# Reordering the three products of a split matmul inside each unit of eight weight tiles

### What does this kernel compute?

```python
hn = modulated_rms_norm(h, sh1, sc1)
proj = hn @ w_in[l]                                   # 2048 -> 5664
...
mixed = jnp.concatenate([attn_out, dn_out], axis=-1) @ w_out[l]
h = h + gt1[:, None, :] * mixed
hn = modulated_rms_norm(h, sh2, sc2)
u = dwconv_centred(hn @ w_up[l], w_ffn_conv[l]) + b_ffn_conv[l]
u_gate, u_val = jnp.split(u, 2, axis=-1)
h = h + gt2[:, None, :] * ((jax.nn.silu(u_gate) * u_val) @ w_down[l])
return rms_norm(h) * final_norm
```

### Which lines change?

A common helper `products` replaces the three loops. Within a unit it goes first through all high-by-high products, then through those with the activations' low halves, and then through those with the weights' low halves. It waits for `hi_made` ahead of the first product and for `lo_made` ahead of the first product with low weights. The waits for single activation tiles (`ready`) stand at the high-by-high products and still ask for the low halves of the tile. Where a unit is cut into pieces, a piece has as many products as before.

```diff
--- before.py
+++ after.py
@@ -1266,33 +1266,30 @@
         def _(pe):
             M, TR = pe.matmul, pe.transpose
 
-            def out_part(g, q, slot, ks):
-
-                if ks[0] == 0:
-                    pe.wait_ge(lo_made.sem, 2 * q + slot + 1)
-                for k in ks:
-                    t = OUT_TILES[g][k]
-                    M(pw[slot][:], w_hi[slot][:, k, :], act_hi[:, t, :], start=k == 0, stop=False)
-                    M(pw[slot][:], w_hi[slot][:, k, :], act_lo[:, t, :], start=False, stop=False)
-                    ins = M(pw[slot][:], w_lo[slot][:, k, :], act_hi[:, t, :], start=False, stop=k == UK - 1)
-                if ks[-1] == UK - 1:
-                    ins.then_inc(unit_used.sem, 1)
-
-            def part(q, slot, ks, bank, n_k=UK, k0=None, hi=act_hi, lo=act_lo, ready=None):
-
-                k0 = slot * UK if k0 is None else k0
-                ks = range(n_k) if ks is None else ks
-                if ks[0] == 0:
-                    pe.wait_ge(lo_made.sem, 2 * q + slot + 1)
-                for k in ks:
-                    if ready:
-                        pe.wait_ge(*ready(k0 + k))
-                    first, last = slot == 0 and k == 0, slot == 1 and k == n_k - 1
-                    M(bank, w_hi[slot][:, k, :], hi[:, k0 + k, :], start=first, stop=False)
-                    M(bank, w_hi[slot][:, k, :], lo[:, k0 + k, :], start=False, stop=False)
-                    ins = M(bank, w_lo[slot][:, k, :], hi[:, k0 + k, :], start=False, stop=last)
+            def products(bank, q, slot, ks, n_k, hi, lo, begin=True, end=True, ready=None):
+
+                for i in range(3 * ks[0], 3 * ks[-1] + 3):
+                    kind, k = divmod(i, n_k)
+                    if i == 0:
+                        pe.wait_ge(hi_made.sem, 2 * q + slot + 1)
+                    if kind == 0 and ready:
+                        pe.wait_ge(*ready(k))
+                    if kind == 2 and k == 0:
+                        pe.wait_ge(lo_made.sem, 2 * q + slot + 1)
+                    w, t = (w_hi, hi) if kind == 0 else (w_hi, lo) if kind == 1 else (w_lo, hi)
+                    ins = M(bank, w[slot][:, k, :], t(k), start=begin and i == 0, stop=end and i == 3 * n_k - 1)
                 if ks[-1] == n_k - 1:
                     ins.then_inc(unit_used.sem, 1)
+
+            def out_part(g, q, slot, ks):
+
+                products(pw[slot][:], q, slot, ks, UK, lambda k: act_hi[:, OUT_TILES[g][k], :], lambda k: act_lo[:, OUT_TILES[g][k], :])
+
+            def part(q, slot, ks, bank, n_k=UK, k0=None, hi=act_hi, lo=act_lo, ready=None):
+
+                k0 = slot * UK if k0 is None else k0
+                products(bank, q, slot, range(n_k) if ks is None else ks, n_k, lambda k: hi[:, k0 + k, :], lambda k: lo[:, k0 + k, :],
+                         begin=slot == 0, end=slot == 1, ready=ready and (lambda k: ready(k0 + k)))
 
             def stream(h, a, b):
 
@@ -1360,16 +1357,10 @@
 
             def kv_part(t, half, ready=None):
 
-                pe.wait_ge(lo_made.sem, 4 * half + t + 1)
-                s = t % 2
-                for k in range(UK):
-                    a = UK * half + k
-                    if ready:
-                        pe.wait_ge(*ready(a))
-                    M(kv_bank[t], w_hi[s][:, k, :], act_hi[:, a, :], start=a == 0, stop=False)
-                    M(kv_bank[t], w_hi[s][:, k, :], act_lo[:, a, :], start=False, stop=False)
-                    ins = M(kv_bank[t], w_lo[s][:, k, :], act_hi[:, a, :], start=False, stop=a == KT - 1)
-                ins.then_inc(unit_used.sem, 1)
+                u = 4 * half + t
+                products(kv_bank[t], u // 2, t % 2, range(UK), UK, lambda k: act_hi[:, UK * half + k, :],
+                         lambda k: act_lo[:, UK * half + k, :], begin=half == 0, end=half == 1,
+                         ready=ready and (lambda k: ready(UK * half + k)))
 
             for t in range(4):
                 kv_part(t, 0, ready=(lambda k: hn_lo.after(0, k + 1)) if t == 0 else None)
```

More of the change, by code:

```diff
@@ L1267, in _ @@
             M, TR = pe.matmul, pe.transpose
-            def out_part(g, q, slot, ks):
-                if ks[0] == 0:
-                    pe.wait_ge(lo_made.sem, 2 * q + slot + 1)
-                for k in ks:
-                    t = OUT_TILES[g][k]
-                    M(pw[slot][:], w_hi[slot][:, k, :], act_hi[:, t, :], start=k == 0, stop=False)
-                    M(pw[slot][:], w_hi[slot][:, k, :], act_lo[:, t, :], start=False, stop=False)
-                    ins = M(pw[slot][:], w_lo[slot][:, k, :], act_hi[:, t, :], start=False, stop=k == UK - 1)
-                if ks[-1] == UK - 1:
-                    ins.then_inc(unit_used.sem, 1)
+            def products(bank, q, slot, ks, n_k, hi, lo, begin=True, end=True, ready=None):
[9 more added lines that the diff above has]
+                    ins = M(bank, w[slot][:, k, :], t(k), start=begin and i == 0, stop=end and i == 3 * n_k - 1)
+                if ks[-1] == n_k - 1:
+                    ins.then_inc(unit_used.sem, 1)
@@ L1294, in part @@
-                if ks[-1] == n_k - 1:
-                    ins.then_inc(unit_used.sem, 1)
+                products(bank, q, slot, range(n_k) if ks is None else ks, n_k, lambda k: hi[:, k0 + k, :], lambda k: lo[:, k0 + k, :],
+                         begin=slot == 0, end=slot == 1, ready=ready and (lambda k: ready(k0 + k)))
             def stream(h, a, b):
```

### What does the profiler show before the change?

How to read it: one execution, slowest core, us unless ns; L and a number is a source line. 1 busy time by engine, 2 the same in 40 slices (tenths; PEclk the granted TensorE clock), 3 DMA queues, 4 the chain that set the end, 5 groups by cost and what they waited for, 6 DMA issues and landing times.

```text
span 2986.7 us, 37260 instructions
## 1 busy us (share of the span) xinstructions
PE 2782.3 (93%) x13062; PEld 2226.1 (75%) x13062; DVE 1588.9 (53%) x1966; ACT 1046.7 (35%) x1281; POOL 224.0 (7%) x270
## 2 busy tenths in 40 slices
PE   1699999899999999899889999999999999999997
PEld 1477867677676768587668888888788887888876
DVE  5847575757576665634454444444434444444454
ACT  4234142423324141514344432443324342222234
POOL 2201211202020211011000000000000000000000
PEclk9699999999998999899999999999999999999998
DMA  9834333324141423114323333333333333333333
GB/s 335 276 113 138 123 99 100 118 72 135 60 149 56 126 73 110 36 50 118 86 73 95 96 89 96 99 97 93 89 100 98 93 96 91 100 93 97 92 92 119
DMA packets 436238, 318.85 MB, mean 107 GB/s; under 512 B 12598, under 2 KB 408545, under 8 KB 435553
## 3 DMA queue, kind: packets, MB, share of 16 engines
q1 hardware_dynamic: 406192, 212.31, 24.5%
q0 software_dynamic: 28928, 104.87, 10.5%
q10 hardware_dynamic: 1073, 1.06, 0.1%
HBM read 314.01 MB, written 4.19 MB: 107 GB/s over the span
## 4 chain that ended last, share of the span: by engine, by line
PE 56%; DVE 2%; ACT 1%; issue 0%; POOL 0%; DVEq 0%; ACTq 0%
PE pw L1291 16%; PE pw L1293 16%; PE pw L1292 16%; PE pw L1275 2%; PE pw L1276 2%; PE pw L1277 2%; DVE hn L1192 0%; DVE w_lo L833 0%; DVE act_lo L1186 0%; PE pd L1545 0%; DVE act_lo L968 0%; PE pd L1532 0%; PE pd L1312 0%; PE pd L1585 0%; PE pd L1610 0%
## 5 line engine op out<-in xcount | busy, mean ns | idle before, releaser
L1291 PE MATMUL pw<-act_hi,w_hi 128*128 128x512 f32 x2048 | 835.9, 408 | 27.9 <-DVE w_lo L833 15.4
L833 DVE TENSOR_TENSOR w_lo<-raw,w_hi 128x1024 fp32r<-128x1024 f32 x426 | 532.2, 1250 | 508.4 <-ACT w_hi L509 506.7
L1293 PE MATMUL pw<-act_hi,w_lo 128*128 128x512 f32 x2048 | 801.2, 391 | 0.0
L1292 PE MATMUL pw<-act_lo,w_hi 128*128 128x512 f32 x2048 | 800.8, 391 | 0.0
L509 ACT ACTIVATE w_hi<-raw 128x1024 fp32r<-128x1024 f32 x426 | 450.4, 1058 | 532.3 <-PE pw L1293 444.6
L1291 PEld LDWEIGHTS pw<-act_hi,w_hi 128*128 128x128 f32 x2048 | 386.7, 189 | 130.2 <-issue 26.0
L1293 PEld LDWEIGHTS pw<-act_hi,w_lo 128*128 128x128 f32 x2048 | 386.1, 189 | 83.2
L1292 PEld LDWEIGHTS pw<-act_lo,w_hi 128*128 128x128 f32 x2048 | 387.0, 189 | 79.4 <-issue 7.9
L1291 PE MATMUL pw<-mh_hi,w_hi 128*128 128x512 f32 x704 | 280.9, 399 | 1.1 <-DVE w_lo L833 1.1
L1293 PE MATMUL pw<-mh_hi,w_lo 128*128 128x512 f32 x704 | 279.0, 396 | 0.0
L1292 PE MATMUL pw<-mh_lo,w_hi 128*128 128x512 f32 x704 | 278.9, 396 | 0.0
(11 more groups left out here) (286 smaller groups left out, 3081.3 us busy)
## 6 DMA issues: line engine op xcount, KB each, us to landing
raw<-in_w_up_dram SPq DMA_DIRECT2D x176, 512.0 KB, 3.9
ada_w<-in_w_ada_dram POOLq DMA_DIRECT2D x128, 512.0 KB, 4.5
raw<-in_w_in_dram SPq DMA_DIRECT2D x88, 512.0 KB, 3.7
raw<-in_w_down_dram SPq DMA_DIRECT2D x64, 384.0 KB, 3.4
raw<-in_w_down_dram SPq DMA_DIRECT2D x64, 320.0 KB, 3.2
raw<-in_w_out_dram SPq DMA_DIRECT2D x32, 512.0 KB, 4.4
LL<-in_w_ada_dram POOLq DMA_DIRECT2D x16, 512.0 KB, 5.6
DQ<-in_w_ada_dram POOLq DMA_DIRECT2D x16, 512.0 KB, 5.3
```

What stands on the lines that cost most here:

```text
L833: V.tensor_tensor(w_lo[slot][:], raw[slot][:], w_hi[slot][:].bitcast(F32), ALU.subtract).then_inc(lo_made.sem, 1)
L1291: M(bank, w_hi[slot][:, k, :], hi[:, k0 + k, :], start=first, stop=False)
L1292: M(bank, w_hi[slot][:, k, :], lo[:, k0 + k, :], start=False, stop=False)
L1293: ins = M(bank, w_lo[slot][:, k, :], hi[:, k0 + k, :], start=False, stop=last)
```

### How fast was the old version?

| | |
|---|---|
| time, median of 3 runs | 2992.14 us (2989.66 to 2992.36) |
| span of the profiled execution | 2986.7 us |
| TensorE matmuls (PE) | 2782.3 us busy, 93% of the span, 13062 matmuls |
| TensorE weight loads (PEld) | 2226.1 us, 75%, 13062 loads |
| VectorE (DVE) | 1588.9 us, 53% |
| ScalarE (ACT) | 1046.7 us, 35% |
| GpSimd (POOL) | 224.0 us, 7% |
| mean granted TensorE clock | 0.963 of full speed; 0.6 in the second fortieth of the span (75 to 149 us) |

### Did it help?

Run time stayed within half a per cent, up by 0.36%.

| | before | after |
|---|---|---|
| time, median | 2992.25 us (2988.89 to 2993.23) | 3003.48 us (2999.19 to 3006.36) |
| span of the profiled execution | 2986.7 us | 3002.0 us |
| mean granted TensorE clock | 0.963 | 0.957 |

The change makes the kernel slower: the ratio is 1.0036, with a 95% interval of 1.0026 to 1.0046, which is 11.2 us between the medians. The profiled executions lie 15.3 us apart, since that of before is one of its fastest.

What follows compares the result with a forecast made beforehand. TensorE was taken as the bound, busy 2782 of 2987 us. Terms of +5.5, +4.5, +1 and −2.2 us summed to +8.8, given as near 3000.5 us, range 2989 to 3010.

Steps and rivals of the forecast that it cites:

- the main mechanism: In units paced by arriving activations, 17 products would stand behind the last arrival where there had been three.
- The units paced by arriving activations: Down-projection changes +5.5 us, second key/value half +4.5, first up-projection +1: forecast 11.0 us together.
- The changes to the down-projection: At four up- to down-projection changes, the last activation tile would be wanted sooner: 1.4 us each, +5.5 us.
- The second key/value half: 14 more products behind the last low half: 3.4 us, near 5 at the low clock; +4.5 us.
- The low clock that the forecast allowed for: Second key/value half: the 14 products' 3.4 us become near 5 if that stretch's low clock stays.
- The first up-projection: Its first unit is paced by arrivals too, but a weights wait behind takes most of the loss: +1 us.
- The output projection: Its 4.13 us wait would end earlier, as high weights are there at 1354.12, not 1356.35: −2.2 us.
- The heads: Low-weight waits, 15.4 us in seven heads, would vanish into longer waits for `TT`; almost no gain.
- The rival of the forecast: Heads keep their gain because the `TT` chain follows TensorE: 15 us off, about 2985 us; chance of faster 0.15.

### Why was the prediction right: the loss is the work left behind the last arrival?

The prediction was 3000.5 us, slower by more than 0.2%; measured were 3003.48 us against 2992.25 us, ratio 1.0036 (1.0026 to 1.0046). The direction and the main mechanism came out as forecast. That the total came so near is in part luck, since errors of single terms cancel. The units paced by arriving activations cost 11.5 us by themselves (forecast 11.0) and the heads 2.8 us by themselves (forecast nothing). Together this is 14.2 us, and the whole change costs 11.2, so the rest gave back about 3 us (forecast 2.2), a figure that is uncertain by as much. The forecast's +8.8 us on its 2992.14 us make 3000.9 us, not quite the 3000.5 that it gives.

**The main cause** is the new order in the few units whose activations are still being made while they run. In tile order three products stand behind the last arriving tile; by kinds, all low products of the unit do. With those units alone in the new order (and the later second parts of the down-projections, which share their code and cost nothing) the kernel took 3004.99 us against 2993.54 us, ratio 1.0039, as much as the whole change costs. With those units alone put back in tile order, the changed kernel took 2987.10 us, ratio 0.9979.

**The changes to the down-projection**, forecast at 1.4 us each for four, cost 1.2 us each, and the same in the two other kernels with this order. The fifth high product waits 1.58 us for a tile that came early enough in the old order, and a wait for weights of 0.22 us goes. The forecast said that the tile would be wanted 2.7 us sooner; its own rows give 2.0 us (1750.23 to 1748.2), and its 1.4 us go by these rows.

**The second key/value half**, forecast at 4.5 us, lost 4.25 us: the next work began 5.20 us behind the last low half, and 0.95 us before the change. Two other kernels with this order lost 4.9 and 5.2 us here, and the two without it nothing. The low clock that the forecast allowed for is in the rows. One product for each arriving tile left the clock at 0.50, the lower level of 1.2 GHz; with three for each tile it rose within the stretch. First the stretch after the change, then that of before:

```profile
147.00:155.00 8.00, 5.20 (x7) 0.50 0.01 3
```
```profile
146.00:155.00 9.00, 8.59 (x24) 0.69 0.00 1
```

So part of what piles up behind the last tile runs at half speed: 2.88 us for eight low-activation products, and 2.00 us for the eight behind them. The first key/value half is paced in the same way; the forecast left it out, and it lost nothing that shows: ahead of the second half TensorE waits for VectorE's `YL` anyway, 7.03 us before the change and 11.90 us after.

**The first up-projection** was forecast at 1 us, because a wait for weights behind it would take most of the loss; this term was too small. The first VectorE instruction on the result of the paced tile came 4.0 us later behind the arrivals than before, 3.9 and 3.8 us later in two other kernels with this order, and no later in the two without it. The clock was 0.50 in place of 0.86 over 11 us of paced products. The wait for weights behind it, 1.97 us before the change, took up 1.5 us of this, and 2.5 us were left (2.4 and 2.3 us in the other two). How far a single trace carries shows in the kernel with the heads alone changed: it has the code of before here and still lost 1.6 us, as its products behind that wait of 1.97 us started 0.43 us apart for a while in place of 0.23.

**The output projection** was forecast at a gain of 2.2 us. The wait at its start fell by 1.5 us, from 4.13 to 2.63 us. From 1325 to 1481 us of the time of before, 2.7 us were gained, 3.7 us in each of two other kernels that start there on the high halves, and 0.1 and 0.2 us in the two that do not. The step holds and was a little too small.

**The heads** are the step that was mis-sized. The forecast said that the waits for low weights, 15.4 us in seven heads, would turn into longer waits for VectorE's `TT` and leave nothing. The count was off: 13.4 us of these waits stand in six heads, and the seventh is the wait of 1.97 us in the first up-projection. That the gain vanishes is right: in the six heads the waits for `TT` went from 15.0 to 24.4 us, and from a head's first VectorE copy to the matmul that waits for `TT` it took 20.9 us in every one of them, before and after. That nothing is left is wrong, since the heads lost time. With the heads' units alone changed the kernel took 2996.31 us against 2993.54 us, ratio 1.0012 (1.0003 to 1.0021). Two waits of 2.0 to 2.6 and 2.5 us, with products between them, became one of 4.1 us. Behind that one the granted clock over the next 7 us was 0.76 in five of the heads and 0.56 in one; before, it had been 1.00 in five and 0.79 in one. The stretch from there to the softmax transposes took 15.1 to 16.4 us in all six heads; before, 14.17 us in five and 15.1 in one. Over all six kernels, the clock fell behind the one wait in 18 of 18 heads and behind the second of two waits in 4 of 18. One of the kernels with two waits has the new order, so it is the merged wait and not the order that costs here. The Trainium skill, "TensorE: Matmul & The Clock Gate", section "Part 1: The HAM clock gate", describes two levels of the clock, the lower one being the state of rest that activity lifts; the trace agrees, with products 0.43 us apart at 0.50 and 0.23 us apart at 1.00. How much of the whole loss this is stays open between 2 and 6 us: by medians 2.8 us with the heads alone changed and 2.2 to 3.5 us back with the wait restored in the heads, by traces 6 us.

**The rival of the forecast**, that the heads keep 15 us and the time is 2985 us, did not happen: the kernel with the heads alone changed would have shown it, and became slower.

**The other parts of the change are a gain.** What is left with the paced units in tile order, starting on the high halves and ordering by kinds, takes 6.4 us off the kernel (2987.10 us against 2993.54 us) in spite of the heads. In that trace the chunks gain 2.3 us, the first up-projection 1.3 and the output projection with the last head 3.2, all places where TensorE had waited for low weights and had nothing else to wait for. The paced units have their share in this, as they too begin on the high halves there: 0.6 us at each change to the down-projection. Expected had been nothing or little outside the output projection. Whether the heads' wait put back would add its 2 us to this was not tried.

### What carries over to other kernels?

When a loop over (tile, kind) is turned into (kind, tile), count for each unit what still stands behind the last operand to arrive: the turn pays where the operand that comes late belongs to the last kind (here the low weights), and costs where it is a tile that every kind needs. So turn the units that have all their tiles, and leave those that run behind a producer in tile order, unless the engine has to wait behind them anyway. A wait taken off an engine is worth its time only if the engine does not wait again before the end for something that does not depend on it; if it does, two short waits become a long one, which here cost TensorE clock as well.

### What was not expected of the hardware?

Behind waits of 2.5 us the granted clock stayed at full speed in 14 of 18 heads, taken over the three kernels that have them, and behind waits of 4.1 us it fell in all 18 heads of the other three, so that one long wait cost 0.9 to 2.2 us more than two short ones with products between them. The four heads that lost most, with a clock of 0.56 to 0.59, also had a wait of 0.6 to 0.8 us for high weights some 7 us before; that this is the reason is not shown. Products that came one by one, every 1.25 to 1.45 us, kept the clock at 0.50, so that the sixteen behind the last tile began at half speed too. The order of the products made no difference to their rate. In the chunks of the MLP they start 0.227 us apart in the up-projection and 0.233 to 0.234 us in the down-projection, before and after, and these 6336 products gained and lost nothing but at the borders, where the steps are.
